# First modulation weights as stationary operand, fetched together

**Trace summary.** One profiled execution on the slowest core, in us unless ns is written; L12 is line 12 of the kernel. 1 busy time (PEld: TensorE's weight loads), 2 busy tenths in 40 slices (PEclk: granted clock), 3 DMA queues, 4 the chain that ended last, 5 costly groups with the idle time before them and its releaser, 6 DMA issues. The chain is left out here.

```text
span 1862.7 us, 35286 instructions
## 1 busy us (share of the span) xinstructions
PE 1652.6 (89%) x15302; PEld 1294.3 (69%) x15302; DVE 799.7 (43%) x1083; ACT 578.4 (31%) x830; POOL 888.3 (48%) x352
## 2 busy tenths in 40 slices
PE   6699978958898887688999999989988799999995
PEld 2388847646777776364888888858867378888884
DVE  1421257666776763666211112680085821212125
ACT  2333235345353331414322223132221331323220
POOL 0443201039869580424778878843423434444442
PEclk9899989979999998798999999979999899999997
DMA  5341100003222131111443443311212112232221
GB/s 225 113 146 46 67 1 1 0 1 116 82 84 97 60 126 48 51 68 48 158 156 136 151 142 135 135 46 68 90 68 91 45 68 91 94 110 90 90 90 45
DMA packets 23449, 161.89 MB, mean 87 GB/s; under 512 B 2592, under 2 KB 3232, under 8 KB 4640
## 3 DMA queue, kind: packets, MB, share of 16 engines
q1 hardware_dynamic: 21744, 153.96, 23.3%
q10 hardware_dynamic: 1584, 6.13, 0.8%
HBM read 157.98 MB, written 2.10 MB: 86 GB/s over the span
## 5 line engine op out<-in xcount | busy, mean ns | idle before, releaser
L206 POOL TENSOR_TENSOR v<-raw,v 128x2048 fp32r<-128x2048 f32 x80 | 374.9, 4687 | 422.7 <-ACT v L195 348.6
L222 PE MATMUL bank<-hm,v 128*128 128x512 f32 x2304 | 538.8, 395 | 21.0 <-DVE hm L1758 10.0
L222 PEld LDWEIGHTS bank<-hm,v 128*128 128x128 f32 x2304 | 438.2, 191 | 122.3 <-issue 17.2
L222 PE MATMUL bank<-hid,v 128*128 128x512 f32 x1536 | 349.5, 389 | 0.0
L222 PEld LDWEIGHTS bank<-hid,v 128*128 128x128 f32 x1536 | 288.3, 188 | 59.9
L195 ACT ACTIVATE v<-raw 128x2048 fp32r<-128x2048 f32 x73 | 139.9, 1916 | 418.8 <-PE bank L222 418.8
L222 PE MATMUL bank<-h,w 128*128 128x512 f32 (+1 forms) x792 | 153.7, 357 | 14.2 <-POOL w L206 11.2
L1887 DVE TENSOR_TENSOR bank<-bank,rl 128x512 f32<-128x512 f32 x64 | 44.8, 700 | 275.9 <-ACT rl L1866 275.9
L222 PEld LDWEIGHTS bank<-h,w 128*128 128x128 f32 x792 | 129.8, 190 | 38.4 <-issue 13.4
L890 POOL TENSOR_TENSOR raw<-raw,cs 128x2048 f32<-128x2048 f32 x24 | 89.9, 3745 | 43.0 <-DVE at L1335 43.0
L1901 DVE TENSOR_TENSOR yb<-bank,yb 128x512 f32<-128x512 f32 x48 | 33.2, 692 | 170.8 <-PE bank L222 170.6
(11 more groups left out here) (277 smaller groups left out, 2304.8 us busy)
## 6 DMA issues: line engine op xcount, KB each, us to landing
raw<-w_in SPq DMA_DIRECT2D x127, 1024.0 KB, 4.7
mraw<-wm_in SPq DMA_DIRECT2D x16, 1024.0 KB, 4.8
xres<-x_in ACTq DMA_DIRECT2D x1, 2048.0 KB, 9.3
xres<-x_in SPq DMA_DIRECT2D x1, 2048.0 KB, 9.1
out_T<-xres ACTq DMA_DIRECT2D x8, 256.0 KB, 2.0
kk<-ctx_in ACTq DMA_DIRECT2D x1, 1024.0 KB, 13.9
csa<-csa_in SPq DMA_DIRECT2D x1, 960.0 KB, 4.6
cst<-cst_in ACTq DMA_DIRECT2D x1, 864.0 KB, 17.3
```

The costliest lines, as they stand in the source:

```text
L206: nc.gpsimd.tensor_tensor(W[1][n % 2][:], raw[n % 2][:], W[0][n % 2][:].bitcast(F32), SUB)\
L222: last = nc.tensor.matmul(bank(b(s, m), 0, hi - lo), W[w][s][:, k, m * P:(m + 1) * P], H[h][:, k, lo:hi], start=(k == 0 and w == h == 0), ...
```

**Timings so far.**

| | before |
|---|---|
| median of 3 runs | 1876.32 us |
| the profiled execution | 1864.56 us, its span 1862.7 us |
| TensorE busy | 1652.6 us (89%), mean granted clock 0.948 |
| VectorE, ScalarE, GpSimd busy | 799.7, 578.4, 888.3 us |
| DMA from 0 to 100 us | 18.03 MB, mean 180 GB/s |

**Task.**

```python
def rms_norm(u, g):
    uf = u.astype(F32)
    y = uf * lax.rsqrt(jnp.mean(uf * uf, axis=-1, keepdims=True) + NORM_EPS)
    return (y * g.astype(F32)).astype(u.dtype)
...
        mod_l = (jax.nn.silu(c) @ mod_w[i] + mod_b[i])[:, None, :]
        sh_a, sc_a, gt_a, sh_m, sc_m, gt_m = jnp.split(mod_l, 6, axis=-1)
        hl = rms_norm(xl, norm_g[i, 0]) * (1 + sc_a) + sh_a
...
            mod_c = (jax.nn.silu(c_ctx) @ mod_w[i] + mod_b[i])[None, None, :]
            csh_a, csc_a, cgt_a, csh_m, csc_m, cgt_m = jnp.split(mod_c, 6, axis=-1)
            hc = rms_norm(xc, norm_g[i, 0]) * (1 + csc_a) + csh_a
...
        if i % 2 == 0:
            yl, yc = ab_mixer(hl, hc, row, col, lp, need_ctx)      # starts with hl @ w_in and hc @ w_in
...
        xl = xl + gt_a * rms_norm(yl, norm_g[i, 1])
        hm = rms_norm(xl, norm_g[i, 2]) * (1 + sc_m) + sh_m
        xl = xl + gt_m * rms_norm(sq_relu_mlp(hm, mlp_w1[i], mlp_w2[i]), norm_g[i, 3])
```

**Modification.** The eight blocks move to an array of their own, `wm0`. Seven are fetched at once, without a wait, into buffers that are idle this early: the two `raw` buffers, two halves of `yb`, two parts of a new buffer `mixed_in` that joins `vT`, `lora` and `gT`, and `att_buf`, which joins `csa` and `kvT`; the eighth follows into `raw[1]` when the second block has been used. The first projection block is fetched when the first modulation block has been used. On TensorE the weights become the stationary operand, 128 columns at a time, and the two columns of `cs` move, so that the result lies in columns at once; the row copies of ScalarE and the 16 transposes are gone. VectorE waits for the eighth block instead of the transposes. `W`, `hT` and the rest are as before.

```diff
--- before.py
+++ after.py
@@ -84,8 +84,8 @@
     GC = C // P
     NBLK = A["w"].shape[0]
 
-    S_MOD0A, S_IN, S_MOD, S_OUT, S_MLP0, S_CIN, S_COUT, S_MLP1 = 0, 8, 19, 43, 47, 79, 91, 95
-    LATE = 16
+    S_IN, S_MOD, S_OUT, S_MLP0, S_CIN, S_COUT, S_MLP1 = 0, 11, 35, 39, 71, 83, 87
+    LATE, EARLY = 16, 8
     assert NBLK == S_MLP1 + 32
 
     prm_at, NPRM = _columns(_PRM)
@@ -154,7 +154,7 @@
     tile_free = [sems(top, f"tile_free{s}0", f"tile_free{s}1") for s in range(2)]
 
     def is_mod(n):
-        return n < S_IN or S_MOD <= n < S_OUT
+        return S_MOD <= n < S_OUT
 
     def nth(n):
 
@@ -236,13 +236,15 @@
     attT = qT
     kk2 = sb(mix, "kk2", [P, 2, PAIRS, N])
     kT, kkT = kk2[:, 0], kk2[:, 1]
-    vT = sb(mix, "vT", [P, PAIRS, N])
-    lora = sb(mix, "lora", [P, 2, N])
-    gT = sb(mix, "gT", [P, T])
+    mixed_in = sb(mix, "mixed_in", [P, (PAIRS + 2) * N + T])
+    vT = mixed_in[:, 0:PAIRS * N].rearrange("p (a n) -> p a n", n=N)
+    lora = mixed_in[:, PAIRS * N:(PAIRS + 2) * N].rearrange("p (a n) -> p a n", n=N)
+    gT = mixed_in[:, (PAIRS + 2) * N:]
     lw = sb(mix, "lw", [P, PAIRS, 2, P])
     att_in = ExitStack()
-    csa = sb(att_in, "csa", [P, NCSA])
-    kvT = sb(att_in, "kvT", [P, 2, N])
+    att_buf = sb(att_in, "att_buf", [P, NCSA + 2 * N])
+    csa = att_buf[:, 0:NCSA]
+    kvT = att_buf[:, NCSA:].rearrange("p (a n) -> p a n", n=N)
     proj = ExitStack()
     hT = [sb(proj, f"h{i}", [P, KT, N], F32R) for i in range(2)]
     W = [[sb(proj, f"w{i}{s}", [P, KT, 256], F32R) for s in range(2)] for i in range(2)]
@@ -252,12 +254,17 @@
         ctxT = kkT[:].rearrange("p a n -> p (a n)")[:, 0:KT * C].rearrange("p (k c) -> p k c", c=C)
         sq, rst = [kT[:, i, :] for i in range(2)], kT[:, 2, :]
         hf = [vT[:, i, :] for i in range(4)]
-        rows = yb[:].rearrange("p k t -> p (k t)")[0:2, 0:S_IN * 256]
+        flat = [yb[:].rearrange("p k t -> p (k t)"), mixed_in, att_buf]
+        early = [raw[i][:].rearrange("p k m -> p (k m)") for i in range(2)] \
+            + [t[:, 2048 * j:2048 * (j + 1)] for t, m in zip(flat, (2, 2, 1)) for j in range(m)]
+        early.append(early[1])
+        early_in = sems(st, *(f"early_in{n}" for n in range(EARLY)))
+        early_used, = sems(st, "early_used")
         S = sems(st, "const_in", "x_in", "csig", "cs_ready", "eps_ready", "mod_ready", "sq_ready", "sq_used",
-                 "ssum_done", "root_ready", "row_copied", "col_done", "hf_ready", "hs_ready", "hhi_ready", "h_even",
+                 "ssum_done", "root_ready", "hf_ready", "hs_ready", "hhi_ready", "h_even",
                  "h_odd", "dve_chain")
         (const_in, x_in, csig, cs_ready, eps_ready, mod_ready, sq_ready, sq_used, ssum_done, root_ready,
-         row_copied, col_done, hf_ready, hs_ready, hhi_ready, h_even, h_odd, dve_chain) = S
+         hf_ready, hs_ready, hhi_ready, h_even, h_odd, dve_chain) = S
         h_ready = (h_even, h_odd)
         streams = ((1, 0, C), (0, C, N))
 
@@ -266,12 +273,14 @@
             def _(sp):
 
                 sp.dma_start(prm[:], A["prm"]).then_inc(const_in, 16)
-                sp_load(sp, 0)
-                sp_load(sp, 1)
-                with sp.Fori(0, S_IN // 2) as turn:
-                    n = 2 * turn
-                    for s in range(2):
-                        sp_next(sp, s, n)
+                for n in range(EARLY - 1):
+                    sp.dma_start(early[n], A["wm0"][n]).then_inc(early_in[n], 16)
+                sp.wait_ge(early_used, 1)
+                sp_load(sp, S_IN)
+                sp.wait_ge(early_used, 2)
+                sp.dma_start(early[EARLY - 1], A["wm0"][EARLY - 1]).then_inc(early_in[EARLY - 1], 16)
+                sp.wait_ge(early_used, EARLY)
+                sp_load(sp, S_IN + 1)
                 sp_next(sp, S_IN)
 
             @block.scalar
@@ -295,11 +304,6 @@
                 nc.scalar.activation(rst[:, C:N], bank(2), ACT.Sqrt, bias=small[:, 0:1], scale=1.0 / D)\
                     .then_inc(root_ready, 1)
 
-                for i in range(S_IN // 2):
-                    for s in range(2):
-                        act.wait_ge(mod_used[s], i + 1)
-                    nc.scalar.activation(rows[:, 512 * i:512 * (i + 1)], bank(4 + i)[0:2], ACT.Copy)\
-                        .then_inc(row_copied, 1)
                 act.wait_ge(mod_ready, 1)
                 for k in range(KT):
                     if k == KT // 2:
@@ -320,12 +324,14 @@
             def _(pe):
                 def modulation(n):
 
-                    pe.wait_ge(raw_loaded[n % 2], 16 * (n // 2 + 1))
-                    at = (n % 2) * 256
-                    for k in range(KT):
-                        last = nc.tensor.matmul(bank(4 + n // 2, at, at + 256)[0:2], cs[:, k, :], raw[n % 2][:, k, :],
-                                                start=k == 0, stop=k == KT - 1)
-                    last.then_inc(mod_used[n % 2], 1)
+                    pe.wait_ge(early_in[n], 16)
+                    for m in range(2):
+                        at = 2 * (2 * n + m)
+                        for k in range(KT):
+                            last = nc.tensor.matmul(bank(1, at, at + 2),
+                                                    early[n][:, 256 * k + m * P:256 * k + (m + 1) * P], cs[:, k, :],
+                                                    start=k == 0, stop=k == KT - 1)
+                    last.then_inc(early_used, 1)
 
                 pe.wait_ge(cs_ready, 1)
                 modulation(0)
@@ -336,14 +342,8 @@
                     nc.tensor.matmul(bank(2), K("ones"), sq[k % 2][:, C:N], start=k == 0, stop=k == KT - 1)
                     nc.tensor.matmul(bank(3, 0, C), K("ones"), sq[k % 2][:, 0:C], start=k == 0, stop=k == KT - 1)\
                         .then_inc(sq_used if k < KT - 1 else ssum_done, 1)
-                for n in range(2, S_IN):
+                for n in range(2, EARLY):
                     modulation(n)
-
-                for t in range(2 * S_IN):
-                    pe.wait_ge(row_copied, t // 4 + 1)
-                    last = nc.tensor.transpose(bank(1, 2 * t, 2 * t + 2), rows[:, t * P:(t + 1) * P],
-                                               K("ident", 0, 2)[0:2])
-                last.then_inc(col_done, 1)
                 keep_warm(6, bank(6))
 
                 pe.wait_ge(root_ready, 1)
@@ -361,7 +361,7 @@
                 dve.wait_ge(root_ready, 1)
                 link(nc.vector.reciprocal(rst, rst))
 
-                dve.wait_ge(col_done, 1)
+                dve.wait_ge(early_used, EARLY)
                 link(nc.vector.tensor_tensor(mod0[:], bank(1, 0, 32).rearrange("p (m c) -> p m c", c=2),
                                              R("modb0", 0, 16).unsqueeze(2).to_broadcast([P, 16, 2]), ADD))
                 dve.sem_inc(mod_ready, 1)
@@ -2021,7 +2021,7 @@
 
     w_in = v["ab_w_in"][0]
     w_in = np.concatenate([w_in[:, 0:512], w_in[:, 768:1280], w_in[:, 512:768], w_in[:, 1280:]], axis=1)
-    stream = [blocks(v["mod_w"][0][:, :2 * D]), blocks(w_in), blocks(v["mod_w"][0][:, 2 * D:]),
+    stream = [blocks(w_in), blocks(v["mod_w"][0][:, 2 * D:]),
               blocks(v["mod_w"][1][:, :2 * D]), blocks(v["ab_w_out"][0])] + mlp(0) + \
              [blocks(v["conv_w_in"][0]), blocks(v["conv_w_out"][0])] + mlp(1)
     f = np.float32
@@ -2042,7 +2042,7 @@
     lw = np.stack([v["rwkv_w2"][0], v["rwkv_a2"][0]], 0).reshape(2, 128, 4, 128).transpose(2, 1, 0, 3)
     xT = v["x"][0].T.reshape(KT, 128, T).transpose(1, 0, 2)
     cT = v["ctx"][0].T.reshape(KT, 128, C).transpose(1, 0, 2)
-    arrays = {"w": np.concatenate(stream), "wm": blocks(v["mod_w"][1][:, 2 * D:]), "prm": prm, "cst": _constants(np, T, C, _CST),
+    arrays = {"w": np.concatenate(stream), "wm0": blocks(v["mod_w"][0][:, :2 * D]), "wm": blocks(v["mod_w"][1][:, 2 * D:]), "prm": prm, "cst": _constants(np, T, C, _CST),
               "csa": _constants(np, T, C, _CSA),
               "x": xT, "ctx": cT,
               "lw": lw, "g2": v["rwkv_g2"][0]}
```

**Outcome.** The kernel now needs 0.79% more time.

| | before | after |
|---|---|---|
| median (9 runs each) | 1874.43 us | 1885.92 us |
| lowest to highest | 1865.40 to 1879.48 us | 1878.94 to 1895.48 us |
| profiled execution, its span | 1864.56, 1862.7 us | 1882.06, 1880.2 us |
| mean granted clock | 0.948 | 0.936 |
| TensorE busy, its weight loads busy | 1652.6, 1294.3 us | 1676.4, 1336.4 us |

The ratio is 1.0079, 95% interval 1.005 to 1.0107: slower by 0.8%. The granted clock is TensorE's, as a share of its full speed; full clock is 1.00.

A forecast was written before the change was run, and what follows sets the result against it. The prediction took the wait for the first modulation vector, ended by TensorE, as the bound: first pair to 27.7 us, sums to 40, six blocks (4 and 34 us) to 78, not 59.8. About 17 us more gave 1893; forecast 1892, 1875 to 1900.

The forecast's parts named there:

- The new stream is priced at 0.215 us an instruction: Modulation blocks on TensorE: each load of 128x128 weights with two moving columns takes 0.215 us, against 0.118 in another such stream.
- The first pair of blocks runs slow, 13.8 us: First two modulation blocks on TensorE: 64 instructions at 0.215 us take 13.8 us, ending at 27.7 us.
- The sums take 10.5 us and about 2 for a slow start: Norm sums on TensorE behind the first two blocks: 10.5 us plus about 2, ending at 40 us.
- Of the other 192 instructions some 34 at full rate, the rest at 0.215 us: Last six modulation blocks: 34 instructions before the clock falls take 4 us (an estimate), 158 at 0.215 take 34 us.
- The sum: First modulation vector ready at about 78 us, not 59.8; that adds about 17 us, giving 1893 us.
- More transfers at once may delay x to about 22 us: Start of the kernel: more simultaneous transfers may bring x only at about 22 us, hidden behind TensorE's first blocks.
- Removing the gaps gives about 5 us: Six modulation blocks behind the norm sums: the change removes TensorE's gaps waiting for weights, about 5 us.
- Everything later shifts rigidly: All work after the first modulation vector is untouched and should move by the same time.
- The other side, a clock that stays full, would end at 1874 us: Six blocks at 0.118 us an instruction take 22.7 us, vector at 57.5, kernel 1874; chance of within 0.5%: 0.18.

**Why the prediction was right.**

The prediction said 1892 us, 1875 to 1900, and slower at 0.76; measured were 1885.92 us, ratio 1.0079 (1.005 to 1.0107).

**The main cause: in the stream with two moving columns TensorE falls to a granted clock of 0.50, and the whole kernel waits for it.** The first modulation vector was ready at 59.82 us and is ready at 79.04, and the first 140 us of projection behind it shift by the same 19 us. Of the 19.2 us, 12.8 arise behind the norm sums, where the clock falls from 1.00 to 0.50 within the stream of six blocks (38.8 us from the sums to VectorE's add of the bias instead of 26.0), and 6.4 ahead of that, where the first two blocks never reach the full rate and the sums begin without it. With only the operand order changed and the old fetch kept, the vector came at 78.88 us and the kernel took 1890.62 us (ratio 1.0116). With the same loads but 128 moving columns instead of two the clock stayed at 1.00, the vector came at 55.40 us and the kernel took 1874.35 us, level with the kernel before (1.0012, 0.9983 to 1.004). At full clock a block of the new order costs 32 x 0.106 = 3.4 us (0.106 us was measured in a stretch at 1.00, in the kernel with a dense matmul behind each 16 instructions), which is what a block of the old order costs, 16 x 0.216 = 3.5 us. So without the clock of 0.50 there is next to nothing to lose.

**The new stream is priced at 0.215 us an instruction.** Right. The price is that of a stream of one-column matmuls elsewhere in the kernel before: 64 instructions, 13.78 us, granted clock 0.50 although the engine was busy for 5.00 of 5.00 us. The other such stream, 24 instructions at 0.118 us, stood at 1.00, so the choice between the two prices was one between two clocks. The changed kernel shows the row of the slow one for its first pair, 64 instructions in 13.78 us, and 0.50 from 46 to 78 us. Behind the sums the stream met 1.00 and fell to 0.50 on its way, some 2.4 us in. In these runs the clock of the six blocks went with the moving columns: with two it fell to 0.50 (the changed kernel, the operand order alone, dense work between the groups), with 128 and with 256 it stayed at 1.00. What TensorE must do to keep it was not shown. What the rows add is that an engine that is busy by its bars, with weight loads back to back (32.00 of 32.00 us), can still stand at 0.50.

**The first pair of blocks runs slow, 13.8 us.** Right, 13.64 us to the first sum (13.59 to 27.23). Before, the pair began slow as well, but with 256 moving columns the full rate came within it: 9.35 us from 13.96 to 23.31, where two blocks at the full rate take 6.9. With 128 moving columns in the new order it came within it too (9.90 us).

**The sums take 10.5 us and about 2 for a slow start.** Right, 13.0 us.

**Of the other 192 instructions some 34 at full rate, the rest at 0.215 us.** No run shows the 4 us at full rate that the 34 come from; the author named no source for them. The runs showed some 2.4 us and 22 instructions in their place. The first 64 took 11.24 us (51.48 - 40.24), which is about 22 at 0.106 us and 42 at 0.213, and all six blocks and the add 38.8 us against the forecast 38.

**The sum.** The terms put the vector at 78 us against 59.8, which is 18.2 us later, but the prediction carried on 17 and gave no reason. The measured shift of the vector is 19.2.

**More transfers at once may delay x to about 22 us.** Wrong, though without a price. ScalarE's first square, which waits for x, ctx and the constants, began at 19.31 us (19.03 before) with seven blocks queued beside them, and at most 0.9 us later than before in the other kernels that fetch early; the transfers ran at 421 GB/s until past 32 us.

**Removing the gaps gives about 5 us.** Right in kind, a little less in size: the vector gained 4.2 us. With the early fetch and the old operand order the vector came at 55.63 us and the kernel took 1865.69 us (0.9964, 0.9937 to 0.9992). In the changed kernel this gain is lost: at 6.8 us for a block TensorE runs without a gap even with the old fetch of one block at a time.

**Everything later shifts rigidly.** Right within what can be read. The long run of projection matmuls moved from 92.83 to 112.08 us, and the two profiled executions differ by 17.5 us at the end; from the start of that run to the end of the mixer the kernel before took 670.4 us and the changed one 668.2, with the same code, and that makes most of what lies between 17.5 and 19.2. The medians differ by less, 11.5 us, so the forecast lies 6 us above the measured time, and the interval of the ratio (9 to 20 us) holds both this and the forecast of +17 us. Nine executions of either kernel spread by 14 to 17 us, so the 8 us between the shift of the vector and that of the medians can be chance; no trace shows where they went, and why the mixer varies was not studied.

**The other side, a clock that stays full, would end at 1874 us with no change.** That did not happen with two moving columns. The kernel with 128 moving columns kept the clock and took 1874.35 us, with the vector at 55.40 us instead of the reckoned 57.5.

**What to carry to other kernels.**

Before a matmul is turned round so that the big matrix is the stationary operand and a vector moves, look in a trace at the clock of such a stream. Here both orders cost the same per block at full clock (3.4 and 3.5 us), and only the one with 256 moving columns kept that clock; the other took 6.8 us. Dense work around the stream did not save it: behind the norm sums the clock stayed at 1.00 for some 2.4 us only, and a dense matmul behind each 16 instructions only made the kernel longer (1906.13 us). Where the turned order is wanted for its layout (no copies, no transposes), a moving operand repeated by a stride of zero held the clock at 1.00, with 0.112 us an instruction instead of 0.213; how few columns would do was not tried, and it brought no gain over the kernel before (1874.35 against 1872.55 us). What did gain was the early fetch with the old order, 1865.69 us. Read the granted clock beside the busy share: the stream from 46 to 78 us was busy for 32.00 of 32.00 us at clock 0.50, and an instruction of it took 0.213 us against 0.106 at 1.00.

**What the runs showed of the hardware.**

- The price of a load of 128 float32 weight columns with a two-column matmul went with TensorE's clock: 0.106 us an instruction at 1.00 (39.31 to 41.01 us, with dense work between the groups), 0.213 at 0.50 (51.48 to 65.13 us, the changed kernel), twice as long.
- With 128 moving float32 columns behind each such load an instruction took 0.112 us at clock 1.00, hardly more than the 0.106 with two columns. Other 128-column float32 matmuls (line 1024 of the kernel before) stand as 240 in 35.0 us busy, 0.146 each, in groups of 6 in 0.87 us.
- One float32 matmul of 512 columns behind each 16 two-column instructions did not hold the clock; it fell some 8 us after the norm sums had ended (0.85 from 47 to 48 us, 0.50 from 48 to 49). With no such matmuls it fell some 2.4 us after them.
- In the changed kernel the granted clock stands at 1.00 in the windows from the start, while up to about 32 us the spacing of the instructions is that of 0.50 (0.213 us, 64 from 13.59 to 27.23; 2.05 us for a pair of 512-column instructions that takes 1.02 later): in these traces the column can't be trusted there, and the spacing tells the level.
